# mLSTM queries and keys projected in four 64x64 parts of the array, two banks at a time

### Which function is being tuned?

```python
def _headwise(x, w):                      # 512 blocks of 4x4 on 2048 features
    b, t, _ = x.shape
    return jnp.einsum('btni,nio->btno', x.reshape(b, t, A_NBLK, A_BLK), w).reshape(b, t, A_INNER)

def _mlstm_mixer(h, C0, n0, m0, w_in, conv_w, conv_b, wq, wk, wv, ...):
    xm, z = jnp.split(h @ w_in, 2, axis=-1)
    xc = jax.nn.silu(_conv_centred(xm, conv_w, conv_b))
    q, k, v = _headwise(xc, wq), _headwise(xc, wk), _headwise(xm, wv)
    ...
    # in the scan, per head and chunk: s = q.k, num = s.v + q.C, den = s + q.n,
    # C_new = decay C + k^T v, n_new = decay n + k
    ...
    y = ((hn + skip * xc) * jax.nn.silu(z)) @ w_out
```

### What does the change do?

Each head's queries and keys are computed by eight 64x64 matmuls instead of four 128x128 ones: a 128x128 weight has two filled 64x64 blocks on its diagonal. Input rows 0 to 63 go to the first bank of a pair and rows 64 to 127 to the second, and each bank takes its two halves from two different input tiles. Both banks are waited for before the four matmuls of a pair; each bank is released to ScalarE after its second one. A head's features thereby stand in another order in the query and key tiles, and the state C and the normaliser n are loaded in that order: C in four transfers of 64 partitions instead of two of 128, n in eight instead of one. `LANDED` counts the transfers of a ring buffer.

```diff
@@ -27,7 +27,7 @@
 P = 128
 D = 1024
 CONSTS = 1
-VECTORS = 15
+VECTORS = 22
 LATE = 7
 FOLD_IN = 7
 KD = D // P
@@ -52,6 +52,8 @@
 LEVELS = 7
 MOD_CHUNKS = 6
 MC = 3 * D // MOD_CHUNKS
+G = 2
+GR = P // G
 Q = 4
 QR = P // Q
 SLOTS = 2
@@ -119,6 +121,18 @@
 
 
 CHUNK0, TILE0, LAST_USE = plan()
+
+
+def landed():
+
+    transfers = [2] * len(LAST_USE)
+    for (name, _), g in CHUNK0.items():
+        if name[:3] == "c0_":
+            transfers[g] = 2 * G
+    return [16 * sum(transfers[g % 2:g + 1:2]) for g in range(len(transfers))]
+
+
+LANDED = landed()
 
 
 def trunk(nc, i, o):
@@ -412,13 +426,9 @@
         def _(sp):
             def halves(slot, dst, src):
 
-                n = len(dst) if isinstance(dst, list) else None
                 for e in range(2):
-                    if n:
-                        sp.dma_start(dst[e], src[e]).then_inc(ring_full[slot], 16)
-                    else:
-                        k = slice(e * dst.shape[1] // 2, (e + 1) * dst.shape[1] // 2)
-                        sp.dma_start(dst[:, k], src[:, k]).then_inc(ring_full[slot], 16)
+                    k = slice(e * dst.shape[1] // 2, (e + 1) * dst.shape[1] // 2)
+                    sp.dma_start(dst[:, k], src[:, k]).then_inc(ring_full[slot], 16)
 
             def chunk(g, dst, src):
 
@@ -456,7 +466,11 @@
             rows(sp, V_SKIP, i["a_skip"])
             rows(sp, V_BOG, i["b_out_g"])
             rows(sp, V_BA, i["b_b_a"])
-            rows(sp, V_N0, i["state_mlstm_n"])
+            for g in range(G):
+                for k in range(HT):
+                    sp.dma_start(vrow[k:64:HT, seg(V_N0 + g * GR, GR)],
+                                 i["state_mlstm_n"].rearrange("a j d h (g k p) -> g k (a j d h) p", g=G, k=HT)[g, k]
+                                 ).then_inc(vec_in, 16)
             for r0, g in ((V_QG, i["c_q_g"]), (V_KG, i["c_k_g"])):
                 for half in range(2):
                     sp.dma_start(vrow[r0 - 2 * P:r0 - 2 * P + 1, seg(2 * P + half * CDH, CDH)], g).then_inc(vec_in, 16)
@@ -475,9 +489,13 @@
                         mod_chunk(l + 1, 2 * h)
                         g = CHUNK0[f"c0_{h}", l]
 
-                        chunk(g, [ring[g % 2][:, seg(d * 2048, 2048)].rearrange("p (k n) -> p k n", k=HT)
-                                  for d in range(2)],
-                              [i["state_mlstm_C"][0, j, d, h].rearrange("(k p) n -> p k n", p=P) for d in range(2)])
+                        sp.wait_ge(acc_ready, LAST_USE[g - 2] + 1)
+                        for d in range(2):
+                            for n in range(G):
+                                sp.dma_start(
+                                    ring[g % 2][seg(n * GR, GR), seg(d * 2048, 2048)].rearrange("p (k n) -> p k n", k=HT),
+                                    i["state_mlstm_C"][0, j, d, h].rearrange("(g k p) n -> g p k n", g=G, k=HT)[n]
+                                ).then_inc(ring_full[g % 2], 16)
                         mod_chunk(l + 1, 2 * h + 1)
                     stream("out", l, 4, i["a_w_out"][j], 256, AT_)
                 elif kind == 1:
@@ -536,7 +554,7 @@
                 def body(turn, slots, before=0):
                     for s, slot in enumerate(slots):
                         w3 = ring[slot][:, 0:k * cols_].rearrange("p (k n) -> p k n", k=k)
-                        pe.wait_ge(ring_full[slot], turn * 32 + 32 * ((g0 + s) // 2 + 1 + before))
+                        pe.wait_ge(ring_full[slot], turn * 32 + (LANDED[g0 + s] + 32 * before))
                         together = 2 if ready and not before and s == 0 else 0
                         if together:
                             ps = [bank(t0), bank(t0 + 1)]
@@ -615,7 +633,7 @@
                 if n < MOD_CHUNKS:
                     g = CHUNK0[f"modrow{n}", l]
                     ps = bank(tile(f"modrow{n}", l))
-                    pe.wait_ge(ring_full[g % 2], 32 * (g // 2 + 1))
+                    pe.wait_ge(ring_full[g % 2], LANDED[g])
                     w3 = ring[g % 2][:, 0:KD * MC].rearrange("p (k n) -> p k n", k=KD)
                     for k in range(KD):
                         q = k % Q
@@ -662,15 +680,23 @@
 
                 ia = A_BEFORE[l]
                 tiles = qkv_tiles(l, h)
+
+                def grouped(m):
+
+                    for k0 in range(0, HT, G):
+                        ps = [bank(tiles[HT * m + k0 + k]) for k in range(G)]
+                        for k in range(G):
+                            r = slice(GR * k, GR * k + GR)
+                            for g in range(G):
+                                e = (HT * g + k0 + k) // G
+                                ins = mm(ps[k][GR * g:GR * g + GR, 0:W], bd4[r, m, e, r], xc3[r, HT * h + e, :], True, True)
+                            ins.then_inc(acc_ready, 1)
+
                 if part != 1:
                     pe.wait_ge(bd_ready, AH * ia + h + 1)
-                    for e in range(HT):
-                        mm(bank(tiles[e])[:, 0:W], bd4[:, 0, e, :], xc3[:, HT * h + e, :], True, True
-                           ).then_inc(acc_ready, 1)
+                    grouped(0)
                 if part != 0:
-                    for e in range(HT):
-                        mm(bank(tiles[4 + e])[:, 0:W], bd4[:, 1, e, :], xc3[:, HT * h + e, :], True, True
-                           ).then_inc(acc_ready, 1)
+                    grouped(1)
                     for t in range(NT):
                         ps = bank(tiles[8 + t])
                         for e in range(HT):
```

### What did one profiled run look like?

How to read it: one execution, slowest core, us unless ns; L and a number is a source line. 1 busy time by engine, 2 the same in 40 slices (tenths; PEclk the granted TensorE clock), 3 DMA queues, 4 the chain that set the end, 5 groups by cost and what they waited for, 6 DMA issues and landing times.

```text
span 1805.2 us, 16418 instructions
## 1 busy us (share of the span) xinstructions
PE 1629.5 (90%) x6325; PEld 1005.0 (56%) x6325; DVE 608.9 (34%) x1020; ACT 495.5 (27%) x944; POOL 167.2 (9%) x158
## 2 busy tenths in 40 slices
PE   4898999999989899967889998789899988999898
PEld 2454545766665554556555545555455556666655
DVE  1432004346340202365420344541532024645410
ACT  2201234334420114342211213441102243344200
POOL 1000001101100000043035000001000000111000
PEclk9999998999999999988999999899899989999999
DMA  5325222243322321254048233343032212112221
GB/s 190 140 93 186 93 93 93 93 150 131 117 71 93 121 93 47 93 193 157 0 126 178 93 105 105 129 153 99 19 125 95 93 47 93 47 71 70 92 76 54
DMA packets 96692, 185.97 MB, mean 103 GB/s; under 512 B 4881, under 2 KB 21681, under 8 KB 96625
## 3 DMA queue, kind: packets, MB, share of 16 engines
q1 hardware_dynamic: 87368, 158.40, 25.6%
q0 software_dynamic: 8640, 26.46, 4.9%
q10 hardware_dynamic: 616, 0.16, 0.1%
HBM read 164.47 MB, written 20.54 MB: 102 GB/s over the span
## 4 chain that ended last, share of the span: by engine, by line
PE 83%; DVE 8%; ACT 4%; DMA 2%; issue 2%; SPq 1%; DVEq 0%; ACTq 0%
PE acc L517 67%; PE mix L517 15%; DMA ring<-in_w_mod 2%; DVE dx L1637 1%; DVE hT L1568 1%; DVE rd L1550 1%; PE acc L582 1%; DVE fqk L1673 1%; PE mix L944 1%; DMA cst<-in_c_k_g 1%; DVE mix L1386 1%; ACT cp L1311 0%; DVE rstd L1684 0%; DVE gat L1652 0%; ACT cpt L1317 0%
## 5 line engine op out<-in xcount | busy, mean ns | idle before, releaser
L517 PE MATMUL acc<-hT,ring 128*128 128x385 f32 x1664 | 548.7, 491 | 15.8 <-DVE hT L1393 14.4
L517 PEld LDWEIGHTS acc<-hT,ring 128*128 128x128 f32 x1664 | 317.8, 192 | 244.4 <-issue 22.8
L517 PE MATMUL acc<-z,ring 128*128 128x385 f32 x512 | 166.8, 487 | 2.8 <-ACT rstd L1016 1.8
L517 PEld LDWEIGHTS acc<-z,ring 128*128 128x128 f32 x512 | 96.6, 189 | 73.0 <-issue 5.1
L517 PE MATMUL mix<-qs,ring 128*128 128x256 f32 x512 | 115.9, 388 | 10.8 <-DVE qs L1552 10.8
L517 PEld LDWEIGHTS mix<-qs,ring 128*128 128x128 f32 x512 | 99.1, 195 | 32.4 <-issue 18.6
L1405 DVE SCALAR_TENSOR_TENSOR y<-acc,modv,y 128x128 f32 x64 | 23.4, 413 | 216.4 <-PE acc L517 216.4
L517 PE MATMUL acc<-ring,hT 128*128 128x512 f32 x192 | 84.4, 601 | 0.0
L517 PE MATMUL acc<-xc,bd 128*128 128x385 f32 x128 | 53.6, 539 | 16.0 <-DVE hT L1568 8.4
L517 PE MATMUL acc<-vtok,kw 128*128 128x512 f32 x128 | 61.9, 611 | 1.8 <-ACT cst L1016 1.8
L517 PEld LDWEIGHTS acc<-ring,hT 128*128 128x128 f32 x192 | 37.0, 193 | 47.3 <-issue 47.3
(11 more groups left out here) (299 smaller groups left out, 2108.0 us busy)
## 6 DMA issues: line engine op xcount, KB each, us to landing
ring<-in_w_mod SPq DMA_DIRECT2D x48, 1024.0 KB, 7.4
ring<-in_a_w_in SPq DMA_DIRECT2D x32, 1024.0 KB, 7.4
ring<-in_state_mlstm_C SPq DMA_DIRECT2D x16, 1024.0 KB, 7.7
out_new_C<-cst POOLq DMA_DIRECT2D x32, 512.0 KB, 3.3
ring<-in_a_w_out SPq DMA_DIRECT2D x16, 1024.0 KB, 7.8
ring<-in_c_w_in SPq DMA_DIRECT2D x16, 1024.0 KB, 7.5
ring<-in_b_w_in SPq DMA_DIRECT2D x12, 1024.0 KB, 6.4
ring<-in_b_w_out SPq DMA_DIRECT2D x4, 1024.0 KB, 6.3
```

The source lines that it names most:

```text
L517: return nc.tensor.matmul(out, lhsT=lhsT, rhs=rhs, start=start, stop=stop)
```

### What were the times without the change?

| | before |
|---|---|
| median of three runs | 1812.33 us (1811.25 to 1813.67) |
| profiled execution, its span | 1805.2 us |
| TensorE matmul, busy | 1629.5 us, 90% |
| VectorE busy | 608.9 us, 34% |
| ScalarE busy | 495.5 us, 27% |
| chain of waits, share of TensorE | 83% |
| chain of waits, share of VectorE, ScalarE, DMA | 8%, 4%, 2% |
| matmuls of the queries and keys, `acc<-xc,bd` | 128 instructions, 53.6 us busy |

### What happened to the run time?

Change in run time: +2.2%.

The changed kernel takes 1853.03 us (1850.16 to 1855.06, four runs) against 1812.69 us before (1811.25 to 1813.67, the three runs of the table and a fourth): a ratio of 1.022, 95% interval 1.0198 to 1.0242, slower by 40 us.

The account below looks back on a forecast made before the run. The prediction took a chain passing between engines to bound the kernel around the change. Lost overlap 11 us, two first heads about 1 each and the start 1 summed to +14: 1826 us, range 1812 to 1843.

Parts of the forecast that it names:

- the array's time is not what binds: Around the query and key matmuls: a chain passing between engines binds, not TensorE's 90% share; slower given 0.75.
- The rival: If array time binds, 64 tiles x 0.65 us are halved, -21 us, ending at 1791 us; faster given 0.15.
- the four parts would run together: Query and key matmuls: the four parts run together as the gate's narrow parts do, halving the array time.
- filling and emptying no longer overlap: Query and key banks: a pair takes 0.81 + 0.84 plus about 0.2, 1.85 us; 6 heads x 1.85 = 11 us.
- Its two terms: Per head after the first: queries +0.7 us and keys +1.15 us, both on the path.
- For the queries: From the mean's bank coming free to ScalarE's squares: 2.9 us moves to about 3.6, +0.7.
- For the keys: From the square's bank being freed to the values' first weight load: 2.2 us becomes 3.35, +1.15.
- the first heads of the two layers would cost about 1 us each: First head of each of two layers: no mean to wait for, about +1 us each.
- the start would cost 1 us: Kernel start: seven more small transfers precede the one releasing TensorE at 23.7 us, queued behind large ones; +1.
- thinner work that may lower the clock for a while: TensorE: thinner work may lower its clock for a while; not in the sum, only widens the range's upper side.

### Why was the prediction right in its path and too low in its size?

The main cause of the 40 us is the wait for both banks at once, with the clock that it costs: with each bank waited for by itself, and all else as changed, the kernel took 1826.4 us instead of 1853.0; and with that wait alone put into the kernel before, its full 128x128 matmuls kept, it took 1845.9 us, 34 more. About 26 of the 40 us came through a lower TensorE clock: with useless matmuls put in the idle gaps the changed kernel took 1827.1 us, 25.9 less. The two savings, 26.6 and 25.9, are not to be added, since separate waits bring back the overlap and part of the clock at once. What they leave is clock again for the most part: with separate waits and some useless matmuls in the gaps the kernel took 1816.2 us.

In the traces the six stretches from one head's mean to the next head's scores grew by 31.1 us, 13 of them at full clock and 18 by the clock; the first heads of the two mLSTM layers by 11.7, of which useless matmuls took away 8; the start by 1.6. The forecast, 1826 us and at most 1843, had priced the wait and put the clock at nothing in its sum.

That the array's time is not what binds around the query and key matmuls: right. The query and key matmuls lost a third of their busy time, 53.6 to 36.5 us, and the kernel became slower. Even at a clock of 1.00 a stretch between two heads took 21.0 us against 18.83. The rival, that halved array time would bring the kernel to 1791 us, fell with that. What halved array time would bring with filling and emptying overlapped no run shows: with a wait per bank the stretch took 19.03 us, but there only two parts ran together, and a bank took 0.86 us, as long as a full tile.

That the four parts would run together: right in the changed kernel, which waits for both banks. Eight instructions, a pair of tiles, took 0.88 us; a full tile had taken 0.81.

That filling and emptying no longer overlap, 1.85 us a stretch and 11 us in all: right, and close. A pair was estimated at 1.85 us; in the trace the second pair of keys starts 1.92 us after the first (358.61 and 360.53). At a clock of 1.00 a stretch took 21.0 us against 18.83, so 2.2 us, 13 for the six. Its two terms hold as well. For the queries, 3.6 us were forecast from the mean's bank coming free to ScalarE's squares; in the stretch that kept its clock the bank is free at 1626.94, and the squares begin at 1630.66, 3.7 us later, where it was 2.9 before:

```profile
1630.66 1.76 ACT L1177 ACTIVATE hT<-hT 128x385 f32<-128x385 f32 x4
```

For the keys, 3.35 us were forecast from the moment the bank of the sum of squares is free to the values' first weight load; it took 3.5 (358.46 to 361.97), where it was 2.2 before. The Trainium skill, page "TensorEngine Tiling (Array Packing)", section "Gotcha 1: PSUM Pressure", says that row tiles (parts of the array's rows) go to different banks and that the software must synchronise them. Here each bank takes the parts of one half of the rows, so the trace agrees with the first; no run puts two row tiles into one bank. The wait for both banks, which the change put in, is not needed for the synchronising: with a wait per bank the stretch took 19.03 us.

That the first heads of the two layers would cost about 1 us each: too low. They cost 6.6 and 5.2 us in the trace. With useless matmuls put behind each pair there, 3.7 us were left for the two together, at a clock of 0.83 and 0.81 instead of 0.64 and 0.65, so about 8 of the 11.7 went with the clock.

That the start would cost 1 us for the seven more transfers of the normaliser n: about right, 1.6 in the trace. It was not tried alone; in the four traces that have these transfers TensorE's first matmul starts at 24.46 to 25.30 us, in the two that do not at 23.73 and 23.86.

The step that failed is the clock. It was named, as thinner work that may lower the clock for a while, but left out of the sum and let into the range's upper end alone, as 17 us. It was the largest term: about 26 us. The row for it stood in the trace before. In the first heads of the two mLSTM layers the clock was 0.87 and 0.83; in layer 0's, TensorE waits 3.62 us, and the six tiles that follow take 5.94 us, 0.99 each, where between two heads, at 1.00, three took 2.41 us, 0.80 each:

```profile
267.55 5.94 PE L517 MATMUL acc<-xc,bd 128*128 128x385 f32 x12 [3.62 <-ACT aq L1016]
```

In the first stretch between two heads of the changed kernel TensorE idles 2.1 us before the first pair of query tiles, 1.0 before the second and 1.45 before the sums of squares, with 0.88 us of work between the first two, and as much (1.56 us where the clock has fallen) before the third; the granted clock of five such stretches, a mixture of the two levels of 2.4 and 1.2 GHz, falls to 0.85 or 0.74, and work that the change does not touch pays: eight sum instructions took 4.51 us instead of 2.83, and over the whole kernel that group 54.2 instead of 44.7 us. The Trainium skill, page "TensorE: Matmul & The Clock Gate", section "A second HAM failure mode: psum-queue depth-cycling", tells of a kernel that cycles through PSUM banks, in which TensorE idles so often for short times between groups that its clock swings. This trace agrees, with 0.85 and 0.74 in five of six stretches and 1.00 in all six once the gaps were filled.

How far smaller parts lower the clock by themselves is open. With full matmuls and the joint wait, four of six stretches fell below 1.00 (0.80, 0.80, 0.93, 0.80), so small parts are not needed for the loss. With small parts and a wait per bank all six were at 0.84 to 0.92, where the kernel before, with such waits and full parts, was at 1.00. But the gaps differ there too: from the mean to the sums of squares TensorE idles 1.25, 0.58 and 1.10 us with the small parts, and 1.40 and 1.09 us before. No run has small parts and the gaps of before.

### What carries over to other kernels?

Where two banks rotate between an engine that fills and one that empties, wait for each bank by itself. Here the wait for both made filling (0.88 us a pair) and emptying (0.87) follow one another, and a stretch grew by 2.2 us although its filling had been halved. Before making TensorE's work smaller in a stretch that already waits, look in the trace at the granted clock of other stretches that wait, and price its loss: here work behind the gaps took up to 1.8 times its time (1.56 us for a pair instead of 0.88), and that cost more than the wait itself, about 26 us against some 17. And ask which tiles must be free at once for a packing to work: here, with two banks, the four parts run together only if both are free, and then nothing is left to be emptied meanwhile.

### What did the runs show of the hardware that had not been expected?

Added useless work made the kernel faster: 44 full products, whose array time by an estimate of 0.65 us each comes to some 28 us (0.91 or 0.92 us a product in the stretches of the trace, with the tail), saved 25.9 us; the clock of the six stretches rose to 1.00, and that of the two first heads from 0.64 and 0.65 to 0.83 and 0.81. The clock is also not steady from one like stretch to another: the same code took 20.99, 23.4 and 26.45 us in one execution of the changed kernel, at 1.00, 0.85 and 0.74. And two 64x64 parts that go to one bank took 0.86 us, the four that go to two banks 0.88: a full tile had taken 0.81, so only the four together halved the time of a tile.
